# Reordered ends of two expert layers, a first stage by halves, and ScalarE tables loaded ahead, in a one-core network of four layers

### What is the reference?

```python
def adaln(cond, w, b):
    return jax.nn.silu(cond) @ w + b                  # w: 1024 x 6144

sh_m, sc_m, ... = split(adaln(c, mod_w, mod_b), 6)    # and the same for c_ctx
u = rmsnorm(x, g) * (1 + sc_m) + sh_m                 # operand of q, k, v, gates
uc = rmsnorm(ctx, g) * (1 + sc_c) + sh_c
p = u @ w_in

y[block] = (silu(xb @ w1[e]) * (xb @ w3[e])) @ w2[e]  # xb: the tokens of expert e
out = zeros(N, D).at[slot_tok].add(y * slot_gate)
```

### What was edited?

Four things are done; the values that come out are the same.

1. First stage by halves. The chunks come as `mod0_0`, `mod0_2`, the upper half of the rows of `dq`, then `mod0_1`, `mod0_3`, the upper half of `dk`, the lower half of `dq`, the context tokens, the lower half of `dk`. From `mod0_0` and `mod0_2` follow scale and shift of features 0 to 511, so the first four activations of `operand` and the first four matmuls of each `dq` and `dk` unit go ahead; `mod0_1` and `mod0_3` are multiplied between them into banks 4 and 5, and the other four of each follow. The statistics and the transposes of the context come later.
2. Ends of A and B. The places and the scatter of the last but one unit, and the places of the last, are put between the two halves of the last `up`; after it only the last unit is left.
3. Tables. `load_table` runs an activation of one number, with an output that nobody reads, ahead of a wait, so that the table is loaded there.
4. After layer 1's experts SP waits for the last slice of w2 to land before it issues the loads of layer 2. (Six semaphores for constants also become one counter, with the same waits.)

```diff
-    names = [f"mod0_{c}" for c in range(4)]
-    names += ["dq", "dk", "dv", "gates", "mk", "mq", "mo", "mv"]
+    names = ["mod0_0", "mod0_2", "dq", "mod0_1", "mod0_3", "dk"]
+    names += ["dv", "gates", "mk", "mq", "mo", "mv"]
...
-            sp.dma_start(ring[:, 1, :, :], wsrc["mod0_1"]).then_inc(sem("chunk_in1"), 16)
-            sp.dma_start(TOK[:, :, :], A["ctx"][0].rearrange("(t p) d -> p t d", p=P)).then_inc(sem("ctx_loaded"), 16)
+            sp.dma_start(ring[:, 1, :, :], wsrc["mod0_2"]).then_inc(sem("chunk_in1"), 16)
+            sp.dma_start(ring[:, 2, 0:KC // 2, :], wsrc["dq"][:, 0:KC // 2, :]).then_inc(sem("dq_rows"), 16)
...
+            load("mod0_1")
+            load("mod0_3")
+            holder[3], holder[0] = ("late_mod", 1), ("late_mod", 2)
+            slot_free(1)
+            sp.dma_start(ring[:, 1, 0:KC // 2, :], wsrc["dk"][:, 0:KC // 2, :]).then_inc(sem("dk_rows"), 16)
+            sp.dma_start(ring[:, 2, KC // 2:, :], wsrc["dq"][:, KC // 2:, :]).then_inc(sem("chunk_in2"), 16)
+            sp.dma_start(TOK[:, :, :], A["ctx"][0].rearrange("(t p) d -> p t d", p=P)).then_inc(sem("ctx_loaded"), 16)
+            sp.dma_start(ring[:, 1, KC // 2:, :], wsrc["dk"][:, KC // 2:, :]).then_inc(sem("chunk_in1"), 16)
...
+            sp.wait_ge(sem(f"moe_down_in{(MOE1.blocks - 1) % RING}"), MOE1.counts()[f"down_in{(MOE1.blocks - 1) % RING}"])
             for n in ["za2", "za1", "za0", "woA0", "woA1"]:
                 load(n)
...
+            mod_job("mod0_0")
+            mod_job("mod0_2")
+            first_mod_turn(0)
             turn_normed(XN, 1)
...
+            first_mod_turn(2)
+            tok_unit("dq0", T1, 0, w[0], fresh=True, ks=early)
+            late_mod_job(0)
+            tok_unit("dq1", T1, 1, w[0], ks=early)
+            late_mod_turn(0)
+            late_mod_job(1)
+            tok_unit("dk0", T1, 0, w[1], ks=early)
+            late_mod_turn(1)
+            tok_unit("dk1", T1, 1, w[1], ks=early)
...
+                    def places_between():
+                        turn_places(last - 1, ("added", 4 * (last - 1)))
+                        for p, b in enumerate((3, 6, 7, 1)):
+                            scatter_pair(last - 1, p, banks[b], ("hidden", m.rounds - 1) if b == 1 else ("places_taken", last))
+                        turn_places(last, ("added", 4 * (last - 1) + 1))
...
-                            up(r - 1, turn=False)
+                            up(r - 1, turn=False, between=places_between if r == m.rounds else None)
...
+            def load_table(function):
+                act.activation(sm[:, 501:502], sm[:, 502:503], function)
...
+            def late_mods():
+                for i in range(2):
+                    act.wait_ge(sem("late_mod"), i + 1)
+                    act.activation(first_parts[:, i, :], banks[4 + i][:, :], ACT.Copy).then_inc(sem("late_mod_taken"), 1)
+                act.wait_ge(sem("mod_cols"), 2)
...
+            operand(T1, SCL[:, 0, :], MODX[:, 0, 0:8], pause=late_mods)
+            root()
             operand(T2, SCL[:, 1, :], MODC[:, 0:8])
...
             moe(MOE1, SCL[:, 4, :], MODX[:, 1, 24:32])
+            load_table(ACT.Sqrt)
...
+                        if r == m.rounds:
+                            place_slots(final)
+                            for p, b in enumerate((3, 6, 7, 1)):
+                                add(final - 1, p, banks[b])
```

More of the change, by code:

```diff
@@ L367, in plan_banks @@
 def plan_banks():
-    names = [f"mod0_{c}" for c in range(4)] + [f"mod0_{c}T" for c in range(4)]
+    names = ["mod0_0", "mod0_2", "mod0_0T", "mod0_2T"]
     names += ["dq0", "dq1", "dk0", "dk1", "dkc0", "dkc1", "dv0", "dv1", "dvc0", "dvc1", "gts"]
@@ L1332, in tokens_of, with up @@
                     return XQ[q % 2][:, k, at + 32 * c:at + 32 * c + 32]
-                def up(r, turn=True):
+                def up(r, turn=True, between=None):
                     for q in range(4):
@@ L1354, in up @@
                             turn_hidden(r - 1)
+                        if between and not half:
+                            between()
                 def up_quarter(q, s, r):
@@ L1444, in paired_rounds @@
                     left = None
+                    last = m.units - 1
+                    def places_between():
[3 more added lines that the diff above has]
+                        turn_places(last, ("added", 4 * (last - 1) + 1))
                     for r in range(m.rounds + 2):
@@ L1470, in paired_rounds @@
                         if r in m.downs_first:
[L1471 to L1473 removed]
+                            up(r - 1, turn=False, between=places_between if r == m.rounds else None)
+                        if r % 2 == 1 and 3 <= r < m.rounds:
+                            turn_places(turned, left)
                             turned += 1
@@ L1845, in _, with operand @@
             turn = [0]
-            def operand(dst, scl=None, shf=None, ready=True):
+            def operand(dst, scl=None, shf=None, ready=True, pause=None):
                 for b in range(4):
+                    if pause and b == 2:
+                        pause()
                     act.wait_ge(sem("turned"), 4 * turn[0] + b + 1)
@@ L1884, in _ @@
                                 ACT.Silu), "silu_c")
-            for c in range(4):
-                if c in (0, 1):
-                    root()
-                o = take(f"mod0_{c}")
-                freed(act.activation(first_parts[:, c, :], o[:, :], ACT.Copy), f"mod0_{c}")
+            load_table(ACT.Sqrt)
+            for c in (0, 2):
+                o = take(f"mod0_{c}")
+                freed(act.activation(first_parts[:, c // 2, :], o[:, :], ACT.Copy), f"mod0_{c}")
+                if c == 0:
+                    root()
+            def late_mods():
[3 more added lines that the diff above has]
+                act.wait_ge(sem("mod_cols"), 2)
             act.wait_ge(sem("mod_cols"), 1)
-            operand(T1, SCL[:, 0, :], MODX[:, 0, 0:8])
+            operand(T1, SCL[:, 0, :], MODX[:, 0, 0:8], pause=late_mods)
+            root()
             operand(T2, SCL[:, 1, :], MODC[:, 0:8])
@@ L2144, in paired_rounds @@
                             take_round(r - 2)
+                        if r == m.rounds:
+                            take_results(m.units - 2)
+                            take_places(m.units - 2)
+                            take_places(m.units - 1)
                         if 1 <= r <= m.rounds:
@@ L2525, in gains, with first_cols @@
                 return dve.scalar_tensor_tensor(SCL[:, i, :], sc, 1.0, g, ALU.add, ALU.mult)
-            for c in range(4):
+            def first_cols(i):
+                half = lambda v: v.rearrange("p (w h k) -> p w h k", w=2, h=2)[:, :, i, :]
+                bias = half(PCOL[:, 0, 0:16])
+                for v in (MODX[:, 0, 0:16], MODC[:, :]):
+                    m = dve.tensor_tensor(half(v), half(v), bias, ALU.add)
+                step(m)
+                k = slice(4 * i, 4 * i + 4)
+                g = PCOL[:, 0, 48 + 4 * i:52 + 4 * i]
+                dve.scalar_tensor_tensor(SCL[:, 0, k], MODX[:, 0, 8 + 4 * i:12 + 4 * i], 1.0, g, ALU.add, ALU.mult)
+                step(dve.scalar_tensor_tensor(SCL[:, 1, k], MODC[:, 8 + 4 * i:12 + 4 * i], 1.0, g, ALU.add, ALU.mult), "mod_cols")
+            for c in (0, 2):
                 o = take(f"mod0_{c}T")
```

119 lines of the change are left out of this document (70 added, 49 removed).

### What did one profiled run look like?

One profiled execution on the slowest core, in us unless ns is written; L12 is line 12 of the kernel. 1 busy time (PEld: TensorE's weight loads), 2 busy tenths in 40 slices (PEclk: granted clock), 3 DMA queues, 4 the chain that ended last, 5 costly groups with the idle time before them and its releaser, 6 DMA issues.

```text
span 2226.8 us, 30002 instructions
## 1 busy us (share of the span) xinstructions
PE 2048.2 (92%) x12470; PEld 999.4 (45%) x12470; DVE 496.4 (22%) x1255; ACT 367.4 (16%) x845; POOL 116.2 (5%) x275
## 2 busy tenths in 40 slices
PE   5999999999999999999999999859799978979995
PEld 2584647777677443222222222225433326643331
DVE  2143841000159320000000001012411113231113
ACT  2023431000341321000100010012111002021111
POOL 2000000000000000000000000000000100000010
PEclk9999999999999999999999999979899999979998
DMA  9242359442773589999999999981599995089995
GB/s 333 76 151 72 118 180 367 144 141 95 247 271 107 207 328 363 405 410 398 404 402 409 411 398 412 413 330 52 239 392 421 422 407 186 14 348 423 422 417 239
DMA packets 192025, 644.26 MB, mean 289 GB/s; under 512 B 11635, under 2 KB 44875, under 8 KB 156043
## 3 DMA queue, kind: packets, MB, share of 16 engines
q1 hardware_dynamic: 165440, 469.92, 55.3%
q0 software_dynamic: 25824, 172.09, 18.9%
q10 hardware_dynamic: 619, 0.23, 0.0%
HBM read 641.15 MB, written 1.05 MB: 288 GB/s over the span
## 4 chain that ended last, share of the span: by engine, by line
PE 75%; DMA 12%; SPq 5%; DVE 3%; issue 2%; ACT 2%; DVEq 0%; ACTq 0%; POOLq 0%
PE bank L1367 13%; PE bank L970 12%; PE bank L981 9%; PE bank L1404 8%; PE bank L1275 7%; PE bank L1350 7%; DMA ring<-in_w_up 6%; SPq L762 5%; DMA ring<-in_l_moe_w 4%; PE bank L1286 3%; PE bank L1323 3%; PE bank L1435 2%; PE bank L1592 1%; PE bank L1311 1%; PE bank L1426 1%
## 5 line engine op out<-in xcount | busy, mean ns | idle before, releaser
L1367 PE MATMUL bank<-ring,wide 128*32 128x512 f32 x3520 | 412.0, 598 | 24.4 <-DMA ring<-in_l_moe_w 22.7
L1404 PE MATMUL bank<-dreg,RB 128*32 128x512 f32 x2592 | 312.8, 601 | 10.0 <-DMA dreg<-in_l_moe_w 4.7
L1367 PEld LDWEIGHTS bank<-ring,wide 128*32 128x32 f32 x3520 | 108.5, 110 | 278.9 <-issue 246.3
L1350 PE MATMUL bank<-ring,wide 128*32 128x512 f32 x1408 | 172.7, 613 | 22.7 <-DMA ring<-in_w_up 21.3
L981 PE MATMUL bank<-wide,ring 128*128 128x256 f32 x832 | 182.1, 380 | 0.6 <-ACT wide L1857 0.6
L3006 DVE TENSOR_TENSOR H<-SG,bank 128x256 f32<-128x256 f32 x82 | 34.7, 423 | 659.3 <-ACT SG L2088 659.3
L981 PEld LDWEIGHTS bank<-wide,ring 128*128 128x128 f32 x832 | 157.9, 191 | 22.9 <-issue 1.3
L1404 PEld LDWEIGHTS bank<-dreg,RB 128*32 128x32 f32 x2592 | 79.1, 110 | 191.4 <-issue 182.4
L970 PE MATMUL bank<-ring,wide 128*128 128x512 f32 x352 | 154.4, 594 | 2.2 <-DMA ring<-in_w_kv 1.0
L1275 PE MATMUL bank<-wide,ring 128*128 128x256 f32 x704 | 153.7, 379 | 0.8 <-DVE MODX L2519 0.8
L1275 PEld LDWEIGHTS bank<-wide,ring 128*128 128x128 f32 x704 | 133.7, 190 | 23.0 <-issue 4.3
(11 more groups left out here) (444 smaller groups left out, 1605.7 us busy)
## 6 DMA issues: line engine op xcount, KB each, us to landing
ring<-in_l_moe_w SPq DMA_DIRECT2D x120, 1024.0 KB, 16.7
dreg<-in_l_moe_w POOLq DMA_DIRECT2D x88, 1024.0 KB, 8.6
dreg<-in_w_down POOLq DMA_DIRECT2D x64, 1024.0 KB, 12.6
ring<-in_w_gate SPq DMA_DIRECT2D x56, 1024.0 KB, 12.4
ring<-in_w_up SPq DMA_DIRECT2D x56, 1024.0 KB, 17.3
ring<-in_l_mod_w SPq DMA_DIRECT2D x24, 2048.0 KB, 8.4
ring<-in_l_moe_w SPq DMA_DIRECT2D x40, 768.0 KB, 12.4
ring<-in_l_ffn_w SPq DMA_DIRECT2D x22, 1024.0 KB, 10.3
```

The costliest lines, as they stand in the source:

```text
L1350: mm = pe.matmul(banks[r % 2][32 * g:32 * g + 32, :].rearrange("p (w n) -> p w n", w=2), tokens_of(m.order[i][0], c, k), w, start=k == 0, ...
L1367: mm = pe.matmul(banks[r % 3][32 * g:32 * g + 32, :].rearrange("p (w n) -> p w n", w=2), tokens_of(m.order[i][0], c, k), quads[:, s, :, k ...
L1404: mm = pe.matmul(banks[4 + 2 * m.lane(m.unit(m.order[i][0])) + h][32 * g:32 * g + 32, :], HQ[:, r % 4, j, 32 * q:32 * q + 32], dring[:, i ...
```

### How long did it take before?

| | |
|---|---|
| median of 3 runs | 2233.1 us (2231.36 to 2234.32) |
| the profiled execution | 2228.38 us, span 2226.8 us |
| TensorE, share of the span | 92%, granted clock 0.968 |
| VectorE, ScalarE, GpSimd | 22%, 16%, 5% |
| DMA | 289 GB/s over the span, 644 MB |

### Did it help?

Change in run time: -0.85%.

The changed kernel took 2213.7 us (median of 4 runs, 2212.1 to 2217.0) against 2233.3: ratio 0.9915, interval 0.9898 to 0.9932, so 19 us less, within 15 and 23. The forecast was 2209, 24 less. The profiled execution took 2213.4 (span 2211.7), where that of before took 2228.4: the pair of traces holds only 15 of the 19 us.

What follows compares the result with a forecast made beforehand. TensorE was taken to bound the kernel, through its idle times and lower-clock stretches. Savings of 8.1 + 5.5 + 1.3 + 3.6 + 4.2 + 1.1 (tables elsewhere) = 23.8 us off 2233.1 gave 2209; range 2202 to 2220.

Steps and rivals of the forecast that it cites:

- The chain: Whole kernel: TensorE is on the chain of waits three quarters of the time, transfers 12%, ScalarE 2%.
- First stage, -8.1: First stage by halves: TensorE reaches `dkc0` at 61.4 instead of 69.5, 8.1 us less, if no transfer is late.
- sharing: Rival, first stage: queued transfers share the engines and land together, so it gives 2.5 instead of 8.1: 2215; chance 0.13.
- the term of TensorE's own work: First stage, from `dq`'s start at 26.7 to `dkc0`: units, late chunks, transposes and context, together 34.6 us.
- The slower rival: First stage: TensorE falls to its lower level in a wait and does not rise, costing 34.6 more: 2244; chance 0.04.
- Layer 1, -5.5 and -1.3 for the table: End of layer 1's experts: shorter wait -3.4, `down` -1.0, scatter -1.1, together -5.5; square root's table loaded ahead, -1.3.
- Ends, -3.6 and -4.2: Ends of layers A and B: places and scatter hidden in the wait for `up`'s second half, A -3.6, B -4.2.
- half of `down`: End of A, after the fourth w2 slice lands: half of `down`'s 3.64 remains, counted as 1.8 us.
- the next loads start a little earlier and share with the slice, 0.4 back: End of A: earlier next loads share with the last w2 slice, turning -4.0 into -3.6.
- POOL's slices do not come late: Denies a rival at both ends: VectorE's place operations delay POOL, fourth slice 2 us later, costing 4 us: 2213; chance 0.14.
- The forecast's sign of it: Ends of A and B: a wait for `dreg` over 2 us inside `down` would mean POOL was late.
- Nothing arrives at the end: Rival: later weight waits absorb the first stage's gain and ends run into their slices: within 4.5 of 2233; chance 0.05.

### Why was the prediction right, and where it was off?

The chain was read rightly: each of the four parts is faster, and the parts left out one by one cost 7.6, 4.0, 5.8 and 2.2 us, 19.6 in all, beside the 19 that was measured. Each of these is known to some 5 us only, so that they meet so well is in part luck. By the forecast's steps:

- First stage, -8.1: about 7 in the times, and in the traces 7 at `dkc0`, less the 1.4 to 1.7 near 157 that no term had. The order of the landings held (`dq`'s half at 20.3 for 20.0, `dk`'s last at 41.7 for 41.6), so sharing is out. The time would not have shown it: that rival's 2.5 does not follow from its own terms, which add to 4.3 (1.28, half of 3.75, half of 2.31) and put it at 2213. (The lower bounds of all terms together give 2222, where the forecast has 2215.) Off was the term of TensorE's own work: 34.6 us were counted at the higher level, but the first half of `dq`, behind the new wait for the operand, runs lower, 1.7 more. The slower rival had this mechanism; it stopped after one half unit.
- Layer 1, -5.5 and -1.3 for the table: measured 5.8 by leaving out the wait, 1.4 by leaving out the tables. The scatter gained 1.8 against the first trace, where 1.1 was taken, and nothing against the second.
- Ends, -3.6 and -4.2: 4 in the times, which leave 7.8 open, and 2.1 and 3.9 in the traces. In B the mechanism and the size hold. In A the term that was mis-sized is half of `down`: it was counted at 1.8, without the lower level that its new wait brings, and took 3.1 to 3.6 in all eight traces. The step "the next loads start a little earlier and share with the slice, 0.4 back" had the right size: they were issued at 1820.10, with three slices still under way, and in six traces the fourth took 12.35 to 12.46 for 12.0. Only in the first trace it took 13.4.
- POOL's slices do not come late. The forecast's sign of it, a wait of over 2 us, is there in A (3.72), but it was set too low: in this trace the first half of `down` ends 7.8 us after the last half of `up` has landed, and before the change the slice landed 9.8 after it, so a slice in time is waited for by 2. POOL's first issue, inside VectorE's eight place operations, and the three behind it, beside VectorE's additions, took what they took before, 0.53 and 1.71, with the same 0.64 between:

```profile
1811.75 0.53 POOL L639 DMA_DIRECT2D dreg<-in_w_down  x1 [27.15 <-DMA ring<-in_w_up]
1812.92 1.72 POOL L639 DMA_DIRECT2D dreg<-in_w_down  x3 [0.64 <-issue]
```

```profile
1810.47 1.87 DVE L3116 TENSOR_SCALAR T<-CB,at_place,at_gates 128x64 f32<-128x64 f32 x8 [4.21 <-PE bank L1460]
```

What the Trainium skill (SBUF — State Buffer, the box on the "DVE blocks DMA" trap) says of POOL's descriptors does not show beside these operations; no run here tried others.

- Tables: the throw-away activation stands right behind its load, so the 1.28 is all there is; the drain that the Trainium skill adds (ScalarE: Activation LUTs, What ACT_TABLE_LOAD costs) does not show:

```profile
1478.34 1.28 ACT L1874 ACT_TABLE_LOAD   x1 [0.20 <-issue]
1479.63 0.20 ACT L1874 ACTIVATE sm<-sm 128x1 f32<-128x1 f32 x1
```

- "Nothing arrives at the end": the pair of traces looked like it, by 5 us. Of these 1.7 (near 157) is given back in every execution, and 3.2 (near 575 and 724) was that execution's. That the sum was made against one execution, and scaled by the 4.7 that it lay below the median, was right in the end; the comparison of the two traces was not, until there were more of each.

### What carries over to other kernels?

A wait that is filled with work by reordering can leave a shorter wait elsewhere, as at both ends here, and work of TensorE behind a wait of some 2 us can run at its lower level (in A always, in B once in eight): two rows of one trace, here 5.37 and 3.70 for the same work, give the price, and throw-away matmuls in the wait can take it back, if they end before the wait does. A last transfer that everything waits for is worth having the engines to itself, if what is put off has slack. Before a gain is called given back, profile both kernels twice: where the same instructions take two different times in two traces of one kernel, it is the execution; where they take one time in all traces of the one and another in all of the other, it is the change.

### What was not expected of the hardware?

The same waits bring the lower level in one execution and not in the next: near 575, behind the same waits, the transposes took 1.91 in one trace of each kernel and 2.87 or 3.08 in the other. And the same wait brings it in all executions of one kernel and in none of another: near 157, behind a wait of 1.0 us, 16 instructions took 7.11 in both traces of before and 8.80 and 8.75 in those of the changed kernel, and 7.10 once TensorE's wait 130 us earlier had been filled. In A's last `down`, behind waits of 2.06 to 3.72 us, it came in all eight traces with the reordered ends and nothing in the wait; in B's, behind 1.6 to 2.3 us, in one of these eight. Between two traces of one kernel the stretches near 575 and 724 add up to 3.1 and 3.2 us, as much as a part of the change is worth.
